# A decoder step on eight cores: another order of the prologue, and other engines and places for some norms

**Profiler page.** The page is one execution under the profiler, slowest core; times in us unless marked ns, Lnnn a source line. Parts: engine busy times, 40 slices in busy tenths (PEclk is TensorE's granted clock), DMA queues, the critical chain, the costliest instruction groups (busy, mean ns, idle before and its releaser), DMA issues.

```text
span 1785.5 us, 28368 instructions; the slowest of 8 cores (1723.7 to 1785.5 us)
## 1 busy us (share of the span) xinstructions
PE 1558.3 (87%) x8427; PEld 730.1 (41%) x8427; DVE 803.4 (45%) x1597; ACT 843.8 (47%) x1956; POOL 111.1 (6%) x162
## 2 busy tenths in 40 slices
PE   0397679479999999899999989999989979899997
PEld 0143234134444444344444444444434544444544
DVE  1116445243555435443655355544544267555223
ACT  2444344243654445553746365545655365345324
POOL 2000000010010000000000000000000003110000
PEclk9699689699999999999999999999999999899999
DMA  8743279998588856445645555464744477357331
GB/s 223 162 116 96 68 135 130 115 173 219 183 206 185 246 195 242 133 158 165 231 148 177 154 203 187 138 167 158 248 139 142 136 206 244 119 148 223 119 119 60
DMA packets 131762, 295.36 MB, mean 165 GB/s; under 512 B 67584, under 2 KB 93184, under 8 KB 105728
## 3 DMA queue, kind: packets, MB, share of 16 engines
q1 hardware_dynamic: 121984, 259.47, 48.5%
q0 software_dynamic: 9632, 34.08, 12.7%
HBM read 266.74 MB, written 48.63 MB: 177 GB/s over the span
## 4 chain that ended last, share of the span: by engine, by line
PE 67%; ACT 10%; DMA 8%; issue 6%; DVE 5%; SPq 3%; ACTq 0%; DVEq 0%; POOL 0%; POOLq 0%
PE pb L558 32%; PE pb L694 21%; PE pb L565 6%; DMA wbf<-s_wr 4%; DMA s_wr<-wbf 2%; ACT s_junk L819 2%; SPq L1588 2%; ACT s_rl L952 1%; ACT s_Pr L910 1%; PE pb L574 1%; DMA s_gfin<-gfin 1%; PE pb L675 1%; DVE s_xnb L1063 1%; PE pb L627 1%; PE pb L661 1%
## 5 line engine op out<-in xcount | busy, mean ns | idle before, releaser
L558 PE MATMUL pb<-s_hnT,s_wr 128*128 128x512 bf16 x2048 | 494.6, 396 | 33.3 <-DMA s_wr<-wall 18.5
L694 PE MATMUL pb<-s_wr,s_aT 128*128 128x512 bf16 x2048 | 475.4, 384 | 11.3 <-DVE s_xres L1071 4.6
L1071 DVE TENSOR_TENSOR s_xres<-pb,s_xres 128x512 f32<-128x512 f32 x320 | 220.0, 690 | 383.1 <-PE pb L694 271.8
L558 PEld LDWEIGHTS pb<-s_hnT,s_wr 128*128 128x128 bf16 x2048 | 199.6, 101 | 282.7 <-issue 83.2
L694 PEld LDWEIGHTS pb<-s_wr,s_aT 128*128 128x128 bf16 x2048 | 196.6, 99 | 255.6 <-issue 45.2
L952 ACT ACTIVATE s_rl<-pb 128x512 bf16<-128x512 f32 x256 | 152.8, 597 | 252.7 <-PE pb L558 251.1
L558 PE MATMUL pb<-s_XN,s_wr 128*128 128x512 bf16 x952 | 212.9, 385 | 1.0 <-DVE s_XN L1107 1.0
L958 ACT ACTIVATE s_aT<-s_rl 128x512 bf16<-128x512 bf16 x256 | 161.6, 631 | 25.8 <-ACT s_rl L952 0.8
L819 ACT ACTIVATE s_junk<-s_xres 128x1024 bf16<-128x1024 f32 x97 | 102.4, 1055 | 85.4 <-DVE s_xres L1071 84.0
L558 PEld LDWEIGHTS pb<-s_XN,s_wr 128*128 128x128 bf16 x952 | 94.1, 99 | 115.1 <-issue 7.3
L910 ACT ACTIVATE s_Pr<-pb,s_mneg 128x128 bf16<-128x128 f32 x256 | 90.4, 365 | 68.0 <-DVE s_mneg L1194 68.0
(11 more groups left out here) (206 smaller groups left out, 1450.7 us busy)
## 6 DMA issues: line engine op xcount, KB each, us to landing
s_wr<-wbf SPq DMA_DIRECT2D x148, 1024.0 KB, 5.9
s_wr<-wall POOLq DMA_DIRECT2D x31, 1024.0 KB, 16.2
s_xres<-x SPq DMA_DIRECT2D x60, 512.0 KB, 7.3
wbf<-s_wr SPq DMA_DIRECT2D x23, 1024.0 KB, 10.2
y<-s_xres SPq DMA_DIRECT2D x32, 512.0 KB, 3.6
s_SGR<-st SPq DMA_DIRECT2D x16, 256.0 KB, 4.4
ss<-s_SGR SPq DMA_DIRECT2D x16, 256.0 KB, 2.8
s_wr<-wbf SPq DMA_DIRECT2D x6, 512.0 KB, 4.7
```

The source lines that it names most:

```text
L558: m = pe.matmul(PB[b][:, :], lhsT=W[:, k, col:col + 128], rhs=rhs[:, k, :], start=(k == 0), stop=(k == 7))
L694: m = pe.matmul(PB[b][:, :], lhsT=aT[:, f, j * 128:(j + 1) * 128], rhs=W[:, f, :], start=(f == 0), stop=(f == 7))
L1071: dve.tensor_tensor(out=h, in0=PB[b][:, :], in1=h, op=ALU.add).then_inc(s("free%d" % b), 1)
```

**Old kernel.**

| what | value |
|---|---|
| time, median of 3 runs | 1800.46 us (1798.08 to 1946.19) |
| the profiled execution's own time | 1786.59 us |
| its span, slowest core (core 1) | 1785.5 us |
| spans of all cores | 1723.7 to 1785.5 us |
| TensorE busy | 1558.3 us (87%) |
| VectorE, ScalarE busy | 803.4 us (45%), 843.8 us (47%) |
| granted TensorE clock, core 1 | 0.941 |
| moved by DMA | 295.36 MB, mean 165 GB/s |

**Task.**

```python
def _layer(h, ln_mix, w_in, lb, hg_norm, sinks, w_out, ln_mlp, w_up, w_down, S0, ck=None, cv=None):
    xn = _rmsnorm(h, ln_mix)                                   # D_MODEL = 1024
    zq, zf, zi, zg, sq, sk, sv = _split(xn @ w_in)             # 512,512,512,512 | 512,128,128
    o_hg, S_new = _hgrn2(zq, zf, zi, zg, lb, hg_norm, S0)      # 4 heads, recurrence with forget gates
    ...
    o_swa = _swa_prompt(q, k, v, sinks)                        # 8 query heads, 2 kv heads, window 128
    ...
    h = h + jnp.concatenate([o_hg, o_swa], axis=-1) @ w_out
    u = _rmsnorm(h, ln_mlp) @ w_up                             # D_FF = 4096
    h = h + jnp.square(jax.nn.relu(u)) @ w_down
    return h, S_new, k_buf, v_buf
...
y_prompt = _rmsnorm(hp, ln_final)
```

**Modification.**

- Prologue: the projections run `zf`, `zq` of group 0, then of group 1, then `zg` of both; group 1's four norms stand together behind `zq` of group 0. All steps are placed with a projection counted as 1.73. The attention of group 0 has its own offsets (`ATT0`) at a step of 14.
- Constants: four small ones and `lnmix` are loaded first, `lnmlp` and `gfin` later, each with a semaphore of its own; the two cache copies (`ks`, `vs`) move into periods 3 and 4.
- Final norms of periods 0 to 6: statistics on VectorE (`n3d`), one `n3r` on ScalarE for four tiles, both behind the period's last projection.
- Periods: other offsets for attention, staging and `n1`; `sv` alternates with `zi`.
- Transposed `n2b` tiles and `sq` of groups 0 and 1 are evicted by ScalarE and no longer by VectorE.
- Decoded sequences: the cache loads are split in two, the first matmuls of `mpv` come ahead of the second ones, and the DMA scratch is 2048 and not 4096.

```diff
 ATT = (("hf", 0.1), ("s0", 1.1), ("e0", 2.3), ("s1", 2.6), ("e1", 4.3), ("hs", 4.6), ("hq", 6.2), ("nz", 6.3),
-       ("hn", 7.2), ("hl", 8.2), ("pt", 8.3), ("ho", 9.7), ("pv", 10.4))
...
+       ("hn", 8.1), ("hl", 8.2), ("pt", 9.3), ("ho", 10.2), ("pv", 11.6))
+ATT0 = (("hf", 0.0), ("s0", 0.6), ("s1", 1.4), ("e0", 3.0), ("hs", 4.9), ("e1", 5.3), ("hq", 7.2), ("nz", 7.3),
+        ("hn", 7.9), ("hl", 8.0), ("pt", 9.3), ("ho", 9.4), ("pv", 12.0))
+STEP = 1.73
...
-    for kind in ("zf", "zq", "zg"):
-        for g in (0, 1):
-            for h in range(4):
-                ev.append((pos, (kind, g, h)))
-                if (kind, g) == ("zf", 0):
-                    ev += [(pos + 0.2, ("n1a", 1, h)), (pos + 0.4, ("n1s", 1, h)), (pos + 0.6, ("n1b", 1, h))]
-                pos += 1
-    ev += gate_items(0, pos - 0.5)
-    for kind, n in (("sq", 4), ("sk", 1), ("zi", 4), ("sv", 4)):
-        for i in range(n):
-            ev.append((pos, (kind, 0, i)))
-            pos += 1
+    for kind, g in (("zf", 0), ("zq", 0), ("zf", 1), ("zq", 1), ("zg", 0), ("zg", 1)):
+        for h in range(4):
+            ev.append((pos, (kind, g, h)))
+            pos += STEP
+        if (kind, g) == ("zq", 0):
+            for j in range(G):
+                ev += [(pos - 0.4 + 0.1 * j, ("n1a", 1, j)), (pos - 0.37 + 0.1 * j, ("n1s", 1, j)),
+                       (pos - 0.34 + 0.1 * j, ("n1b", 1, j))]
+    e = pos
+    ev += gate_items(0, e + 0.5, 3.2, (0.0, 0.7, 2.0, 3.9))
...
+    for i in range(4):
+        ev += [(pos, ("zi", 0, i)), (pos + STEP, ("sv", 0, i))]
+        pos += STEP + 0.45
+    b = e + 15.2
     for j in range(G):
-        b = pos - 1.5 + 6.0 * j
-        ev += att_items(0, j, b)
-        o = b + 11.5
...
+        t = b + 14.0 * j
+        ev += att_items(0, j, t, ATT0)
+        o = t + 12.8
...
-    p3 = pos + 0.5
+    p3 = b + 2.4
     for kind, n in (("sq", 4), ("sk", 1), ("zi", 4)):
         for i in range(n):
             ev.append((p3, (kind, 1, i)))
-            p3 += 2.3
-    end = pos - 1.5 + 18 + 11.5 + 1.0
+            p3 += 6.6
+    end = b + 42 + 12.8 + 2 * STEP
...
-                if q == 3 and nh == 1:
-                    o = at + 88.2 + 2.0 * j if p + 2 < NG else pos + 1.3
-                    ev += [(o, ("n3a", p, j)), (o + 1.2, ("n3s", p, j))]
+                if last and (q, nh) == (3, 1):
+                    ev += [(pos + 1.3, ("n3a", p, j)), (pos + 2.5, ("n3s", p, j))]
...
-        a0, step = (9.8, 11.2) if p == 0 else (1.0, 13.4)
+        a0, step = (9.8, 11.1) if p == 0 else (2.4, 13.3)
...
-        for kind, n in (("zf", 4), ("zq", 4), ("zg", 4), ("sq", 4), ("sk", 1), ("zi", 4), ("sv", 4)):
+        for kind, n in (("zf", 4), ("zq", 4), ("zg", 4), ("sq", 4), ("sk", 1), ("zi", 4)):
             for i in range(n):
                 ev.append((pos, (kind, p + 2, i)))
+                if kind == "zi":
+                    ev.append((pos + 0.5, ("sv", p + 2, i)))
                 pos += 1
...
+        for j in range(G):
+            ev += [(pos + 0.3 + 0.9 * j, ("n3d", p, j)), (pos + 5.3 + 0.9 * j, ("n3s", p, j))]
+        ev.append((pos + 4.3, ("n3r", p)))
...
-    n_const = 7
+    n_const = 4
...
+            elif k == "n3d":
...
+                dve.scalar_tensor_tensor(out=junk3[:, :], in0=xs_[:, :], scalar=1.0, in1=xs_[:, :], op0=ALU.mult, op1=ALU.mult,
+                                         accum_out=ssq3[:, j:j + 1]).then_inc(s("ssq3"), 1)
...
                     if u == 0:
-                        pool.wait_ge(*on(("stage", 0, 2)))
-                    elif u == 1:
+                        pool.wait_ge(*on(("stage", 0, 1)))
+                    elif u == 2:
                         pool.wait_ge(*on(("stage", 1, 2)))
...
+        for dst, src in ((lbl, lbl_d), (hgn, hgn_d), (sinkb, sinkb_d), (sinkS, sinkS_d)):
+            sp.dma_start(out=dst, in_=src).then_inc(s("cst"), 16)
         for j in range(G):
             sp.dma_start(out=xres[j], in_=x_d[j * 128:(j + 1) * 128, :]).then_inc(s("x%d" % j), 16)
...
-        for dst, src in ((lnmix, lnmix_d), (lbl, lbl_d), (hgn, hgn_d), (sinkb, sinkb_d), (sinkS, sinkS_d), (lnmlp, lnmlp_d),
-                         (gfin, gfin_d)):
-            sp.dma_start(out=dst, in_=src).then_inc(s("cst"), 16)
-        sp.dma_start(out=ks_d[:, 0:120, :], in_=ck_d[:, 8:128, :]).then_inc(s("kvc"), 16)
-        sp.dma_start(out=vs_d[:, 0:120, :], in_=cv_d[:, 8:128, :]).then_inc(s("kvc"), 16)
+            if j == 0:
+                sp.dma_start(out=lnmix, in_=lnmix_d).then_inc(s("lnmix"), 16)
...
+            if t == ("sq", 0, 0):
+                sp.wait_ge(*full((("zg", 0, 3), "o")))
+                sp.dma_start(out=lnmlp, in_=lnmlp_d).then_inc(s("lnmlp"), 16)
+            elif t == ("up", 0, 3, 0):
+                sp.dma_start(out=gfin, in_=gfin_d).then_inc(s("gfin"), 16)
+            elif t in (("up", 3, 2, 0), ("up", 4, 2, 0)):
+                sp.wait_ge(*full((("up", t[1], 1, 0), "o")))
+                dst, src = (ks_d, ck_d) if t[1] == 3 else (vs_d, cv_d)
+                sp.dma_start(out=dst[:, 0:120, :], in_=src[:, 8:128, :]).then_inc(s("kvc"), 16)
```

More of the change, by code:

```diff
@@ L48, with att_items, gate_items @@
 ATT = (("hf", 0.1), ("s0", 1.1), ("e0", 2.3), ("s1", 2.6), ("e1", 4.3), ("hs", 4.6), ("hq", 6.2), ("nz", 6.3),
-       ("hn", 7.2), ("hl", 8.2), ("pt", 8.3), ("ho", 9.7), ("pv", 10.4))
-def att_items(g, j, base):
-    return [(base + o, (k, g, j)) for k, o in ATT]
-def gate_items(g, base):
+       ("hn", 8.1), ("hl", 8.2), ("pt", 9.3), ("ho", 10.2), ("pv", 11.6))
+ATT0 = (("hf", 0.0), ("s0", 0.6), ("s1", 1.4), ("e0", 3.0), ("hs", 4.9), ("e1", 5.3), ("hq", 7.2), ("nz", 7.3),
+        ("hn", 7.9), ("hl", 8.0), ("pt", 9.3), ("ho", 9.4), ("pv", 12.0))
+STEP = 1.73
+def att_items(g, j, base, offsets):
+    return [(base + o, (k, g, j)) for k, o in offsets]
+def gate_items(g, base, step, offsets):
     out = []
     for h in range(4):
-        b = base + 2.0 * h
-        out += [(b, ("ga", g, h)), (b + 1.1, ("gs", g, h)), (b + 2.2, ("ge", g, h)), (b + 3.3, ("gm", g, h))]
+        b = base + step * h
+        out += [(b + o, (k, g, h)) for k, o in zip(("ga", "gs", "ge", "gm"), offsets)]
     return out
@@ L70, in prologue @@
     pos = at
-    for kind in ("zf", "zq", "zg"):
-        for g in (0, 1):
-            for h in range(4):
-                ev.append((pos, (kind, g, h)))
-                if (kind, g) == ("zf", 0):
-                    ev += [(pos + 0.2, ("n1a", 1, h)), (pos + 0.4, ("n1s", 1, h)), (pos + 0.6, ("n1b", 1, h))]
-                pos += 1
-    ev += gate_items(0, pos - 0.5)
-    for kind, n in (("sq", 4), ("sk", 1), ("zi", 4), ("sv", 4)):
-        for i in range(n):
-            ev.append((pos, (kind, 0, i)))
-            pos += 1
-    for j in range(G):
-        b = pos - 1.5 + 6.0 * j
-        ev += att_items(0, j, b)
-        o = b + 11.5
-        ev += [(o, ("out", 0, j, 0)), (o + 0.4, ("out", 0, j, 1)), (o + 1.0, ("n2a", 0, j)), (o + 1.6, ("n2s", 0, j)),
-               (o + 2.6, ("n2b", 0, j))]
-    p3 = pos + 0.5
+    for kind, g in (("zf", 0), ("zq", 0), ("zf", 1), ("zq", 1), ("zg", 0), ("zg", 1)):
[9 more added lines that the diff above has]
+    for i in range(4):
+        ev.append((pos, ("sq", 0, i)))
+        pos += STEP
+    ev.append((pos, ("sk", 0, 0)))
+    pos += STEP
+    for i in range(4):
+        ev += [(pos, ("zi", 0, i)), (pos + STEP, ("sv", 0, i))]
+        pos += STEP + 0.45
+    b = e + 15.2
+    for j in range(G):
+        t = b + 14.0 * j
+        ev += att_items(0, j, t, ATT0)
+        o = t + 12.8
+        ev += [(o, ("out", 0, j, 0)), (o + STEP, ("out", 0, j, 1)), (o + 4.3, ("n2a", 0, j)), (o + 6.2, ("n2s", 0, j)),
+               (o + 7.4, ("n2b", 0, j))]
+    p3 = b + 2.4
     for kind, n in (("sq", 4), ("sk", 1), ("zi", 4)):
@@ L103, in period @@
     pos = at
+    last = p == NG - 1
     for q in range(4):
@@ L107, in period @@
             pos += 1
-            if p == NG - 1 and i % 4 == 3:
+            if last and i % 4 == 3:
                 ev.append((pos - 0.5, ("mup", q, i // 4)))
-        if q == 3 and p + 1 < NG:
+        if q == 3 and not last:
             for j in range(G):
@@ L120, in period @@
                 ev.append((pos, ("dn", p, q, nh, j)))
-                if q == 3 and nh == 1:
-                    o = at + 88.2 + 2.0 * j if p + 2 < NG else pos + 1.3
-                    ev += [(o, ("n3a", p, j)), (o + 1.2, ("n3s", p, j))]
+                if last and (q, nh) == (3, 1):
+                    ev += [(pos + 1.3, ("n3a", p, j)), (pos + 2.5, ("n3s", p, j))]
                 pos += 1
-            if p == NG - 1:
+            if last:
                 ev.append((pos - 0.5, ("mdn", q, nh)))
@@ L148, in period @@
                 ev.append((pos - 0.5, ("m" + kind,)))
-        ev += gate_items(p + 2, at + 83.6)
+                if kind == "zi":
+                    ev.append((pos - 0.4, ("msv",)))
+        ev += gate_items(p + 2, at + 83.6, 2.0, (0.0, 1.1, 2.2, 3.3))
     elif p + 2 == NG:
```

(93 more changed lines are left out.)

22 lines of the change are left out of this document (11 added, 11 removed).

**Predicted.** From 240 us on TensorE was taken to bound the kernel; before that it mostly waits. Savings of 15, 18, 21 and 7 us sum to 61, less 6 gives 55: 1745 us predicted, range 1712 to 1778 us.

**Effect.** Faster: a run takes 4.4% less time than it did.

The changed kernel took 1723.92 us in the median of 4 runs (1708.28 to 1735.91), against 1799.27 us for the kernel before, run on the same chips: a ratio of 0.956, with a 95% interval from 0.948 to 0.965. It is faster by 75 us, more than the 55 us that were forecast. The profiled execution took 1708.28 us. One of its four runs, and some of the runs of the kernel before, had a die at a lower clock throughout and are left out of the ratio.

A forecast was written before the change was run, and what follows sets the result against it.

The forecast's parts named there:

- The start would be 15 us earlier: Kernel start: with only small constants awaited and cache copies gone, ScalarE and VectorE start near 11 us, not 26.07; 15 us saved.
- The projections would take 67 us and not 85: Prologue: eight projections at about 2.9 us, a block of 15 us and sixteen at 1.8 us; 18 us saved.
- The first attention would be 21 us shorter: Before the first up-projection: new offsets plan 78 us from the last gate projection, 88 us expected; 21 us saved.
- Seven periods would save about 1 us each: Periods: final norms off ScalarE's queue and value projections between others shorten seven periods by about 1 us each; 7 us.
- The first period's DMA would take 6 us back: First period: DMA share is already 1.09, so its weights come no faster and about 6 us go back.

**Why the time fell by more than was forecast.**

The main cause of the outcome is the middle of the kernel. Periods 2 to 5 took 723.9 us on the slowest core, where they had taken 781.9: 58.0 of the 78.3 us between the two profiled executions. A middle period went from 191.4 to 177.7 us. With attention offsets, the place of sv, and final and first norms all put back, it went back to 191.0 us, so these parts hold the gain. Of it, the offsets alone brought 6.3 us and sv between zi alone 6.4 us; with both it was 179.7 us, and the moved norms brought the last 2.0 us. A little over half of the gain is waits, the rest is clock: with all of these put back TensorE was busy for 182.06 of the 191.40 us of one such period at a granted clock of 0.97, in the changed kernel for 176.06 of 177.80 us at 1.00, so 7.6 us less idle and 6.0 us less busy.

Point by point, as the prediction had it:

- The start would be 15 us earlier, as engines no longer wait for the large constants, which ran beside two cache copies. Right: 15.9 us in the mean of the cores, 18.3 us on the slowest. How much of it is the order of the loads and how much the copies, no run took apart.
- The projections would take 67 us and not 85, with the second group's norms as one block. Right in kind, but 14.7 us were saved (68.1 us to the first gate scan, not 82.8) and not 18. The 85 us held three projections too many: the 184 matmuls counted for the rest are 23 projections, while only 20 of the 24 that feed the gates were left, and the last of these was being evicted at 125.2 us. Of the new prices, the eight projections ahead of the block took 2.0 us each and not 2.9 (5.80 and 10.11 us for 63 recorded matmuls), which hid part of this. The block keeps TensorE from projections for 17 us (43.53 to 60.56), but once; of the sixteen projections behind it the first 49 recorded matmuls took 13.01 us, the next 49 took 10.74.
- The first attention would be 21 us shorter, 88 us from the last gate projection to the first up-projection. Wrong, even in sign: from the first gate scan on it became 7.9 us longer on the slowest core, 123.9 against 116.0, and counted as the forecast counted it, from the last gate projection, it took 125.2 us where it had taken 115.2. The step that failed took the plan's own figures for times. The plan gives a tile 14 us, the chip took 25.4 (132.7 to 208.8 us from the first tile's last residual to the last tile's, in three steps), where it had been 20.8. The first tile is done 6 us earlier behind the first gate scan (37.6 against 44.0 us), and the other three lose 14. With the old order and offsets back, in a kernel that also had the periods' norms back and kept ScalarE's new evictions, a tile took 21.8 us and the same part 116.9 us on cores 0 to 3, so it is the arrangement that costs, not the evictions.
- Seven periods would save about 1 us each, because TensorE was busy 191.34 of 200 us there at a clock of 0.98. This is the step that missed the most. The mechanisms named were part of the right ones, the size was not: 13 us in each of periods 2 to 5. The figures had it: 4% idle and 2% of clock are 6% of a 191 us period, or 12 us. The stretch was read as full, and the attention offsets inside the periods, which brought about half, had no term at all.
- The first period's DMA would take 6 us back. Right in kind, too small: periods 0 and 1 together took 11.1 us more on the slowest core and 21.6 us in the mean, and most of it fell in period 1 (216.1 us against 198.3), where the forecast had it in the first.

So the time came out inside the stated range by luck. Start and projections saved 33.0 us on the slowest core, as forecast (33), but the attention missed by 29 us one way (7.9 longer, not 21 shorter) and the periods by 57 the other (58.0 and 6.4 us less in periods 2 to 5 and 6 to 7, not 7 in all), and the giveback took another 5.

Why the first attention got longer shows in the chain of waits of the changed kernel, around its last tile:

```profile
185.62 0.77 DVE s_mx L1255 x2
187.11 1.15 ACT s_Pr L956 x6
188.25 1.04 ACT s_junk L848 x2
190.08 1.73 DVE s_xnb L1113
192.05 1.01 PE pb L610 x8
193.28 2.47 PE pb L589 x7
...
200.93 0.59 ACT s_omT L987
201.77 6.99 PE pb L589 x24
```

The softmax of one tile (`s_mx`, `s_Pr`) is interrupted, on the same in-order engines, by the second norm of the tile before it (`s_junk`, `s_xnb`, eight transpositions on TensorE), and only then come the tile's remaining steps: the tiles run one after another. What each of these links costs by itself was not measured.

The giveback in period 1 comes with the place of the final norms. In the four kernels that have them moved (the changed one, and those with old attention offsets, with sv behind zi and with the larger scratch) period 1 took 212.9 to 221.3 us in the mean of the cores; in the five that have them back on ScalarE among the projections, whatever else they have, it took 187.4 to 200.7 us, and 198.3 us before the change. With the move alone undone it took 191.9 us and not 216.1. Period 0 goes the other way, 207.6 to 213.4 us with the norms moved against 213.8 to 232.7, so part of this may be waiting that has only changed its period; both periods together took 405.6 us with the move alone undone and 423.7 with it, and one kernel with the norms back needed 433.4. So the move wins 0.9 us in a middle period and costs about 18 us here. It shows in the transfers: the transpositions of the first norms in period 1 landed after 26.7 to 35.2 us in the median where the final norms were moved, after 5.5 to 12.1 us where they were not, and the casting loads after 20.9 to 31.0 us against 10.9 to 12.9. How much a core loses differs within one execution: the two periods took 390.6 us on core 3 and 445.5 us on core 6, which had entered period 0 within 0.6 us of each other, though both run the same order of instructions. The changed kernel's DMAs on core 6 from 219 to 664 us (KB each, median us from issue to landing):

```profile
s_wr<-wall POOLq DMA_DIRECT2D x19, 1024.0 KB, 28.6
wbf<-s_wr SPq DMA_DIRECT2D x14, 1024.0 KB, 15.1
...
s_XN<-s_xnb SPq DMA_TRANSPOSE x8, 36.6
s_hnT<-s_xnb SPq DMA_TRANSPOSE x8, 6.8
```

In the same two periods before, on core 1, they took 20.9, 11.7, 18.6 and 6.6 us. The chain from 505 to 640 us on core 6:

```profile
496.97 17.05 SPq L1667
...
515.02 28.66 DMA wbf<-s_wr
...
544.21 8.65 DMA wbf<-s_wr
...
554.33 13.05 DMA wbf<-s_wr
...
567.90 36.70 DMA wbf<-s_wr
```

SyncE's in-order queue stood 17.05 us on a transposition of the first norms; behind it stand the stores of the cast weights, one after another, each of which a slot waits for before its next load. The Trainium skill, in "DMA: Bandwidth & Descriptors", section "Queues, rings and completion order", says that each DMA engine takes turns between the queues it has work for, packet by packet. The slow transpositions and stores beside a software queue that held 35.7% of the DMA time in this stretch agree with that; no run here takes the casting loads away to show it. The scratch of GpSimd's descriptors is not the cause (426.3 us for both periods with the larger one). Why the place of the final norms makes the transpositions slow was not settled. With the norms moved, the stores of y are issued 12 to 20 us into period 1 and the loads of x for later tiles behind them; that this is the link was not tested.

**What to carry to other kernels.**

A stretch that is 96% busy at a clock of 0.98 is not full: idle share and lost clock have to be added and multiplied by everything that repeats the stretch; here that was 13 us in each of four periods. Find the two or three places in one period where TensorE waits at all, and expect each to give back more than its waits, since the clock comes back with them (here 6.0 us of clock with 7.6 us of idle time). A plan's offsets are no times: check the distance between two tiles of the same stage in the trace before trusting them, and undo each part of a composite change by itself, as here the arrangement of the first attention cost 7 us and the moved final norms, by the medians, some 20 us inside a change that won 75. Read such a part in every stretch: the moved norms help a little in each middle period and lose more than that in the first two.

**What was not expected of the hardware.**

- Short waits cost more than themselves. In the last 22 us of a period, with final norms, offsets and sv put back, TensorE idled for 4.85 us (17.15 us busy) and 93 matmuls were done, at a granted clock of 0.89; with sv between zi it was busy for 21.17 us at 1.00 and did 121. The lower of the two clock levels is 1.2 GHz, so 0.89 means that it was granted for part of the stretch, behind waits of at most 1.8 us each. The Trainium skill, in "TensorE: Matmul & The Clock Gate", Part 1, says that the slow clock is the resting state and that activity lifts it; the trace agrees with that.
- With the waits gone, eight cores at once kept the full clock: 1.00 from 700 to 1180 us on every core of the changed kernel, and 49 matmuls of 512 columns in 10.74 us at that clock, 219 ns each.
- A DMA transposition of a 128x1024 tile can take six times as long in one program as in another. Those of the first norms in period 1 landed after 5.8 us in the median of all cores before the change and after 35.2 us in the changed kernel, whose casting loads took 31.0 us there and not 9.7.
